# A gather ring of seven slots, the eighth place holding a layer's last query tile

## The chip, the cores and the metric

The program runs on one core of a Trainium2 chip. The metric is the device time of one execution in microseconds (us). Three executions of the kernel before took 3024.59, 3026.86 and 3026.28 us; the median is 3026.28 us.

The engines are named as in the profile: PE is TensorE's matmul, PEld its weight load, DVE is VectorE, ACT is ScalarE, POOL is GpSimd and SP is SyncE. Loads of weights are issued by SP on a DMA queue of its own; gathers of expert rows are issued by POOL on another.

## What is computed

Two blocks run one after the other on 256 tokens of 1024 features. The first block (state-space mixer, pooling mixer, four feed-forward networks) is not touched by the change. The second block has two layers; each layer mixes tokens and then runs a network that picks, for every token, 128 experts (8 heads of 16) out of 16384:

```
def peer_ffn(h, w_pq, sub_keys, expert_down, expert_up):
    ...
        q = (t @ w_pq).reshape(T, PEER_HEADS, 2, PEER_HALF)
        s = jnp.einsum('thpk,hpnk->thpn', q, sub_keys, preferred_element_type=jnp.float32)
        top_s, top_i = lax.top_k(s, PEER_TOPK)
        ...
        gate = jax.nn.softmax(best_s, axis=-1)
        u = expert_down[experts]
        act = jax.nn.gelu(jnp.einsum('td,thkd->thk', t, u, preferred_element_type=jnp.float32),
                          approximate=False)
        wgt = (gate * act).astype(t.dtype)
        vv = expert_up[experts]
        return jnp.einsum('thk,thkd->td', wgt, vv)
```

The query weight `w_pq` of a layer is a matrix of 1024 by 2048; the kernel holds it as eight tiles of 128 partitions by 2048 numbers, one for each head.

## The kernel before

**Units.** The second block is cut into four units of 128 tokens: units 0 and 1 are layer 0, units 2 and 3 are layer 1. A unit has a mix (`mix`: eight tiles of `w_in`, attention, convolution, gating, four tiles of `w_out`, then eight query tiles and the key tile, from which `selection` on DVE finds the experts) and 128 picks. A pick is one expert row for each of the 128 tokens.

**A pick.** `gather(n)` on POOL starts an indirect DMA that brings the down and the up row of each token's expert (8 KB for each partition, 1 MB in all) into slot `n % SLOTS` of the tile `rows`. `expert_dot(n)` on DVE (line 2460) waits for the landing and multiplies the down half with the tokens. `weigh_picks` on ACT applies gelu and gate to two picks at a time and builds a diagonal matrix `diag`. `sum_pick` on PE (line 685, tiles `psum<-rows,diag`) adds the weighted up half in PSUM; for some picks `expert_sum` on DVE does it instead (line 1744, `yacc`). That sum releases the slot: `gather(n)` waits for the sum of pick `n - SLOTS`. The first `SLOTS` gathers wait instead for `wq_used`, the use of a query tile, since unit 0's eight query tiles are loaded into the eight slots of `rows` before any gather is made (four DMAs at line 658).

**The order.** The mix of unit g+1 runs beside the picks of unit g. Each engine has its own instruction stream, written by hand: between the pick work of two picks it runs those steps of the next mix whose number (`mix_slot`, `selection_slot`) is due. An engine works through its stream in order, so a mix step that waits for another engine also holds the pick work behind it.

**Weights.** Tiles of the second block's weights pass through `wring2`, four slots of 1 MB. `plan_tiles` gives each tile its slot at build time: slot 0 holds a layer's key tile, the other three are a ring (two in unit 3 and in the end of unit 2, because the last `w_out` tile of unit 2 is held for unit 3). `load2` on SP waits until the tile that had the slot before has been used (`weights2_used`) and then issues the load. `tile2` on PE waits for the landing. Units 1, 2 and 3 load all eight query tiles through the ring: 24 loads. `WQ_AT` are the places 12 to 19 of the query tiles within a unit, and `UNIT_BASE` the number of a unit's first tile.

Picks, gathers and rows are numbered from 0 in what follows, along the 512 gathers of the run.

Of the kernel before, what the change touches and what calls it, by code (L numbers as in the profile page):

```python
# [12 lines left out]
P = 128  # L13
D = 1024
# [22 lines left out]
NEG = -1e30  # L37
PH, TOPK, KEYS = 8, 16, 128
PICKS = PH * TOPK
SLOTS = 8  # L40
DIAGS = 4
UNITS = 4

# [14 lines left out]
def pe_picks(n):  # L58

    return n - dve_picks(n)  # L60
# [38 lines left out]
RING2 = 4  # L99
SCORED = [(), (), (0, 1), (), (2,), (3,), (4,), (5,), (6,), (7,)]  # L100
WQ_AT, KEYS_AT = list(range(12, 20)), 20
# [10 lines left out]

def plan_tiles():

    tiles, loads, last, at = [], [0] * RING2, [None] * RING2, 0
    ring, held = [1, 2, 3], None
    for g in range(UNITS):
        for i in list(range(12)) + (WQ_AT if g else []) + [KEYS_AT]:
            fresh = True
            if g == 0:  # L120
                slot = i % RING2 if i < 12 else 0
            elif i == KEYS_AT:
                slot, fresh = 0, g == 2
            elif i == HELD and g == 3:
                slot, fresh = held, False
            else:
                slot = ring[at % len(ring)]
                at += 1
                if i == HELD and g == 2:
                    held, at = slot, 0  # L130
                    ring = [ring[(ring.index(slot) + d) % 3] for d in (1, 2)]
            loads[slot] += fresh
            tiles.append((slot, fresh, loads[slot], last[slot]))
            last[slot] = len(tiles) - 1
    return tiles
# [49 lines left out]
def program(nc, A):  # L185
    ctx = ExitStack()
    with ctx:
# [6 lines left out]
        def sem(name):  # L194
            return ctx.enter_context(nc.semaphore(name))
# [33 lines left out]
        AREA = 28640  # L229
        arena = sb("arena", [P, AREA])  # L230
# [73 lines left out]
        def second(name, shape, of, off, size):  # L304

            n = 1
            for d in shape[1:]:
                n *= d
            assert off + n <= size, (name, off, n, size)
            first = starts[of] + 4 * off  # L310
            taken_by.append((name, first, first + 4 * n))
            return nc.alloc_sbuf_tensor_at(name, shape, F32, offset=first)
# [36 lines left out]
        e2 = second("e2", [P, PICKS], "wring", 5 * TILE + 1792, RING * TILE)  # L349
        bias_t = second("bias_t", [P, HEADS, T], "arena", 0, AREA)  # L350
        sgw = second("sgw", [P, 2, 4, P], "arena", 2048, AREA)
        rows = second("rows", [P, SLOTS, 2 * D], "arena", 3072, AREA)
        h2tok = second("h2tok", [P, TT, D], "arena", 19456, AREA)
        yacc = second("yacc", [P, D], "arena", 21504, AREA)
        diag = second("diag", [P, DIAGS, P], "arena", 22528, AREA)
# [92 lines left out]
        sgw_ready = sem("sgw_ready")  # L448
        cw_in = sem("cw_in")
        weights2_in = [sem(f"weights2_in{i}") for i in range(RING2)]  # L450
        weights2_used = sem("weights2_used")
        x_turn_done = sem("x_turn_done")
        x_turned = sem("x_turned")
# [43 lines left out]
        eidx_ready = sem("eidx_ready")  # L497
        row_in = [sem(f"row_in{i}") for i in range(SLOTS)]
        dot_done = sem("dot_done")
# [65 lines left out]
        def bank(b, off=0, n=512):  # L565
            return psum[:, b, off:off + n]
# [20 lines left out]
        @block.sync  # L587
        def _(sp):
            loaded = [0]

            def load(src):

                n = loaded[0]
                loaded[0] += 1
                if n >= RING:
                    sp.wait_ge(weights_consumed, n - RING + 1)
                sp.dma_start(wring[:, n % RING, 0:src.shape[1]], src).then_inc(weights_in[n % RING], 16)

            def load_ffn(n, l, f):
                in_w, down_w = (A[k][l, f] for k in ("ffn_w_in", "ffn_w_down"))  # L600
                for i in range(4):
                    load(in_w[i])
                load(down_w[0])
                load(in_w[4])
                load(in_w[5])
                load(down_w[1])
                first = loaded[0]
                with sp.Fori(0, (FFN_ITERS - 3) // 2, 1) as it:
                    for j in range(6):
                        slot = (first + j) % RING  # L610
                        sp.wait_ge(weights_consumed, it * 6 + (first + j - RING + 1))
                        src = down_w[bass.ds(it * 2 + (2 + j // 3), 1)] if j % 3 == 2 else in_w[bass.ds(it * 4 + (6 + 2 * (j // 3) + j % 3), 1)]
                        sp.dma_start(wring[:, slot, :], src.rearrange("a p n -> (a p) n")).then_inc(weights_in[slot], 16)

                loaded[0] += 6 * ((FFN_ITERS - 3) // 2)
                load(down_w[FFN_ITERS - 1])

            sp.dma_start(cols[:], A["cols"]).then_inc(cols_in, 16)
            for i in range(4):
                load(A["ada_w0"][i])  # L620
            load_ffn(0, 0, 0)
            load_ffn(1, 0, 0)
            for lat in range(2):
                load(A["ssd_w_dt"])
                for i in range(12 if lat else 10):
                    load(A["ssd_w_in"][8 + i])
                for i in range(8 if lat else 0):
                    load(A["ssd_w_in"][i])
            for i in range(8):
                load(A["ssd_w_out"][i])  # L630
            load_ffn(2, 0, 1)
            load_ffn(3, 1, 0)
            load(A["pool_w"])
            load_ffn(4, 1, 1)
            def load2(n, src):

                slot, fresh, _, before = TILES2[n]
                if not fresh:
                    return
                if before is not None:  # L640
                    sp.wait_ge(weights2_used, before + 1)
                else:
                    sp.wait_ge(weights_consumed, max(i for i in range(FIRST_TILES) if i % RING == slot) + 1)
                sp.dma_start(wring2[:, slot, :] if len(src.shape) == 2 else wring2[:, slot, :].rearrange("p (a n) -> p a n", a=4), src) \
                    .then_inc(weights2_in[slot], 16)

            for l in range(2):
                for t in range(TT):
                    n = UNIT_BASE[2 * l + t]
                    for i in range(8):  # L650
                        load2(n + i, A["w_in2"][l, W_IN_ORDER[i]])
                    for i in range(4):
                        load2(n + 8 + i, A["w_out2"][l, i])
                    if l == 0 and t == 0:

                        sp.wait_ge(x_part, 28)
                        for i in range(PH // 2):
                            sp.dma_start(rows[:, 2 * i:2 * i + 2, :], A["peer_wq"][l, 2 * i:2 * i + 2].rearrange("a p n -> p a n")) \
                                .then_inc(weights_in[i], 16)
                    load2(UNIT_BASE[2 * l + t + 1] - 1 if 2 * l + t < 3 else len(TILES2) - 1, A["keys"][l].rearrange("a p n -> p a n"))  # L660
                    for i in range(0 if l == 0 and t == 0 else PH):
                        load2(n + WQ_AT[i], A["peer_wq"][l, i])

            sp.wait_ge(layer_out, 3)
            sp.dma_start(A["out"][0:P, :], xres[:, 0, :]).then_inc(out_stored, 16)
            for half in range(2):
                sp.wait_ge(layer_out, 4 + half)
                sp.dma_start(A["out"][P:2 * P, 512 * half:512 * half + 512], xres[:, 1, 512 * half:512 * half + 512]).then_inc(out_stored, 16)
            sp.wait_ge(out_stored, 48)
# [3 lines left out]
        def _(pe):  # L673
# [393 lines left out]
            def tile2(n):  # L1067

                slot, _, loads, _ = TILES2[n]
                pe.wait_ge(weights2_in[slot], 16 * loads)  # L1070
                return wring2[:, slot, :]

# [148 lines left out]
            def sum_pick(n):  # L1221
# [8 lines left out]
                for half in range(2):  # L1230
                    ins = mm(bank(6 + half), diag[:, i % DIAGS, :], rows[:, n % SLOTS, D + 512 * half:D + 512 * half + 512],
                             k == 0, k == PICKS - 1)
# [8 lines left out]
            last = PICKS * UNITS - 2  # L1241
            for half in range(2):
                for n in (last, last + 1):
                    i = pe_picks(n)
                    pe.wait_ge(diag_ready, i + 1)
                    ins = mm(bank(6 + half), diag[:, i % DIAGS, :], rows[:, n % SLOTS, D + 512 * half:D + 512 * half + 512],
                             False, n == last + 1)
# [479 lines left out]
        def _(dve):  # L1727
# [726 lines left out]
            def expert_dot(n):  # L2454

                t, k = (n // PICKS) % 2, n % PICKS
                if k == 0:
                    dve.wait_ge(h2_ready, n // PICKS + 1)
                dve.wait_ge(row_in[n % SLOTS], 16 * (n // SLOTS + 1))
                v.tensor_tensor_reduce(out=rows[:, n % SLOTS, 0:D], in0=rows[:, n % SLOTS, 0:D], in1=h2tok[:, t, :], scale=1.0, scalar=0.0,  # L2460
                                       op0=ALU.mult, op1=ALU.add, accum_out=dots[:, t, k:k + 1]).then_inc(dot_done, 1)
# [238 lines left out]
```

## Time and profile before

| | us |
|---|---|
| median of three executions | 3026.28 |
| the profiled execution, whole | 3024.28 |
| its span, first to last instruction | 3022.5 |
| first gather issued, last pick read by DVE | 1561.4, 3012.6 |
| PE busy | 2605.1 |
| DVE busy | 2175.0 |
| ACT busy | 1110.1 |
| POOL busy | 735.9 |

The profiled execution lies 2.0 us under the median, and 1.8 us of it lie outside the span. The picks take the second half of the span, from 1561 to 3018 us. The page cuts the span into 40 slices of 75.6 us and gives for each the busy share of the engines and the rate of the DMA engines in GB/s.

### The profile page before, as it was taken

How to read it: one execution, taken by the hardware profiler on the slowest of the kernel's cores; microseconds unless marked ns; L12 is line 12 of the kernel's file. 1: busy time of each engine (PE TensorE's matmuls, PEld its weight loads, DVE VectorE, ACT ScalarE, POOL GpSimd, SP SyncE). 2: the span in 40 equal slices, each digit the busy share in tenths (PEclk: the TensorE clock that was granted, in tenths of full speed). 3: DMA queues.
4: the chain of work that ended last, by engine and by line, in shares of the span. 5: the costliest groups of instructions: out<-in, count | busy, mean ns of one | idle time of the engine just before them, and what ended most of it. 6: DMA issues, size and time to landing. Idle time of an engine off the chain costs nothing.

```text
span 3022.5 us, 33024 instructions
## 1 busy us (share of the span) xinstructions
PE 2605.1 (86%) x11564; PEld 1870.2 (62%) x11564; DVE 2175.0 (72%) x3878; ACT 1110.1 (37%) x2377; POOL 735.9 (24%) x683
## 2 busy tenths in 40 slices
PE   7999999999899999999986887778787788776656
PEld 4888888887788888888872454324553245532212
DVE  6885866737559878778349766896668966689676
ACT  4434334326334443434342343223432244332212
POOL 0000000004101000000014433354334433444553
PEclk9999999999999999999999999899889899988878
DMA  8665973330269789489659999999999999999998
GB/s 329 247 234 217 372 276 129 126 126 29 89 228 375 291 309 369 168 325 368 243 226 410 404 403 422 419 419 421 398 421 419 421 421 387 421 421 422 420 418 346
DMA packets 135698, 973.80 MB, mean 322 GB/s; under 512 B 15230, under 2 KB 15238, under 8 KB 17809
## 3 DMA queue, kind: packets, MB, share of 16 engines
q0 software_dynamic: 91088, 661.23, 53.6%
q1 hardware_dynamic: 43184, 304.92, 26.6%
q10 hardware_dynamic: 1296, 6.04, 0.5%
q8 instruction: 68, 1.11, 0.1%
q14 instruction: 62, 0.50, 0.0%
HBM read 971.07 MB, written 1.06 MB: 322 GB/s over the span
## 4 chain that ended last, share of the span: by engine, by line
PE 50%; DMA 27%; DVE 11%; issue 5%; ACT 4%; POOL 1%; DVEq 0%; ACTq 0%; POOLq 0%
PE psum L685 48%; DMA rows<-in_peer,eidx 27%; DVE rows L2460 2%; PE psum L688 2%; DVE yacc L1744 2%; ACT L1254 1%; DVE arena L1890 1%; DVE arena L1741 1%; POOL rows L2606 1%; ACT dots L1254 1%; ACT diag L1254 0%; DMA arena<-in_ada_t 0%; ACT prob L1254 0%; DVE arena L1888 0%; DVE rep L2241 0%
## 5 line engine op out<-in xcount | busy, mean ns | idle before, releaser
L685 PE MATMUL psum<-rows,diag 128*128 128x512 f32 x1456 | 794.4, 690 | 328.6 <-ACT diag L1254 318.0
L2460 DVE CUSTOM_DVE_ANT_0 rows<-rows,h2tok 128x1024 f32<-128x1024 f32 x512 | 626.5, 1225 | 337.7 <-DMA rows<-in_peer,eidx 330.3
L2606 POOL DMA_INDIRECT rows<-in_peer,eidx x512 | 623.2, 1217 | 919.3 <-PE psum L685 537.4
L685 PEld LDWEIGHTS psum<-rows,diag 128*128 128x128 f32 x1456 | 295.8, 216 | 762.3 <-ACT diag L1254 464.7
L1741 DVE TENSOR_TENSOR wlow<-wring,whigh 128x2048 fp32r<-128x2048 f32 x165 | 377.1, 2290 | 129.8 <-ACT whigh L1254 128.1
L1254 ACT ACTIVATE whigh<-wring 128x2048 fp32r<-128x2048 f32 x165 | 315.5, 1914 | 357.2 <-PE psum L685 316.4
L1254 ACT ACTIVATE dots<-dots 128x2 f32<-128x2 f32 x256 | 52.2, 204 | 884.2 <-DVE dots L2460 884.0
L685 PE MATMUL psum<-whigh,u_hi 128*128 128x512 f32 x880 | 347.7, 395 | 6.3 <-DVE u_lo L1744 6.3
L685 PE MATMUL psum<-wlow,u_hi 128*128 128x512 f32 x880 | 344.0, 391 | 0.0
L685 PE MATMUL psum<-whigh,u_lo 128*128 128x512 f32 x880 | 343.8, 391 | 0.0
L2564 POOL DMA_DIRECT2D arena<-in_ada_t x112 | 59.2, 530 | 931.4 <-DVE stage L1890 644.7
L1890 DVE CUSTOM_DVE_ANT_0 arena<-arena 128x1024 f32<-128x1024 f32 x224 | 265.5, 1218 | 6.9 <-DMA arena<-in_ada_t 6.9
L685 PE MATMUL psum<-hid_hi,whigh 128*128 128x256 f32 x880 | 250.5, 285 | 0.4 <-DVE hid_lo L1741 0.4
L685 PE MATMUL psum<-hid_hi,wlow 128*128 128x256 f32 x880 | 248.9, 283 | 0.0
L685 PE MATMUL psum<-hid_lo,whigh 128*128 128x256 f32 x880 | 248.9, 283 | 0.0
L685 PE MATMUL psum<-wring,u 128*128 128x256 f32 x928 | 215.9, 388 | 13.9 <-DMA wring<-in_peer_wq 7.8
L685 PEld LDWEIGHTS psum<-wring,u 128*128 128x128 f32 x928 | 180.5, 195 | 65.0 <-issue 41.9
L685 PE MATMUL psum<-arena,wring 128*128 128x256 f32 (+1 forms) x912 | 200.5, 380 | 0.0
L685 PEld LDWEIGHTS psum<-whigh,u_hi 128*128 128x128 f32 x880 | 166.1, 189 | 40.9 <-issue 7.8
L685 PEld LDWEIGHTS psum<-arena,wring 128*128 128x128 f32 (+1 forms) x912 | 171.3, 189 | 27.3 <-issue 3.6
L685 PEld LDWEIGHTS psum<-whigh,u_lo 128*128 128x128 f32 x880 | 165.7, 188 | 35.2
L1254 ACT ACTIVATE arena<-psum 128x512 f32<-128x512 f32 (+2 forms) x101 | 61.6, 616 | 340.6 <-PE psum L685 340.6
(282 smaller groups left out, 3519.7 us busy)
## 6 DMA issues: line engine op xcount, KB each, us to landing
arena<-in_ada_t POOLq DMA_DIRECT2D x116, 1024.0 KB, 8.5
wring<-in_ffn_w_in SPq DMA_DIRECT2D x110, 1024.0 KB, 6.9
wring<-in_ffn_w_down SPq DMA_DIRECT2D x55, 1024.0 KB, 6.9
wring<-in_w_in SPq DMA_DIRECT2D x32, 1024.0 KB, 9.0
wring<-in_ssd_w_in SPq DMA_DIRECT2D x30, 1024.0 KB, 4.8
wring<-in_peer_wq SPq DMA_DIRECT2D x24, 1024.0 KB, 9.5
wring<-in_w_out SPq DMA_DIRECT2D x15, 1024.0 KB, 9.1
wring<-in_ssd_w_out SPq DMA_DIRECT2D x8, 1024.0 KB, 4.8
```

The lines of the kernel that those rows point to most:

```text
L685: return nc.tensor.matmul(out, lhsT, rhs, start=start, stop=stop, skip_group_check=shared)
L688: return nc.tensor.transpose(out, in_, ident[0:in_.shape[0], 0:in_.shape[0]])
L1254: return nc.scalar.activation(out, in_, fn, **kw)
L1741: return v.tensor_tensor(out, a, b, op)
L1744: return v.scalar_tensor_tensor(out=out, in0=a, scalar=s, in1=b, op0=op0, op1=op1)
L1890: ins = v.tensor_tensor_reduce(out=w, in0=w, in1=crow[:, ADA_VECTOR[n], :], scale=1.0, scalar=0.0, op0=ALU.mult, op1=ALU.add, accum_out=st ...
L2460: v.tensor_tensor_reduce(out=rows[:, n % SLOTS, 0:D], in0=rows[:, n % SLOTS, 0:D], in1=h2tok[:, t, :], scale=1.0, scalar=0.0, op0=ALU.mult ...
L2564: pool.dma_start(aring[:, a % ADA_RING].rearrange("p a b -> p (a b)"), A["ada_t"][it + 4 * (group + a)]) \
L2606: pool.indirect_dma_start(out=rows[:, n % SLOTS, :], out_offset=None, in_=A[f"peer{u // 2}"], in_offset=bass.IndirectOffsetOnAxis(ap=eidx[ ...
```

## The change

`SLOTS` becomes 7, so a gather waits for the sum of the pick seven places before it, and the first seven gathers wait for `wq_used`. `rows` keeps its size: it has `SLOTS + 1` places, and no gather writes the eighth (`QUERY_SLOT`). Unit 0's eight query tiles are loaded into all eight places as before. Unit 1, of the same layer, reads its last query tile from the eighth place and doesn't load it. Unit 2 loads its last query tile into the eighth place, and unit 3 reads it there. These tiles no longer take a place in the ring of `wring2`, so the later tiles fall on other slots of it.

```diff
@@
-SLOTS = 8
+SLOTS = 7
+QUERY_SLOT = SLOTS
@@ def plan_tiles():
-    tiles, loads, last, at = [], [0] * RING2, [None] * RING2, 0
+    tiles, loads, last, at = [], [0] * (RING2 + 1), [None] * (RING2 + 1), 0
@@
                 slot, fresh = 0, g == 2
+            elif i == WQ_AT[-1]:
+                slot, fresh = RING2, g == 2
             elif i == HELD and g == 3:
@@
-        rows = second("rows", [P, SLOTS, 2 * D], "arena", 3072, AREA)
+        rows = second("rows", [P, SLOTS + 1, 2 * D], "arena", 3072, AREA)
@@
+        last_query_in = sem("last_query_in")
@@ def load2(n, src):
+                if slot == RING2:
+                    sp.dma_start(rows[:, QUERY_SLOT, :], src).then_inc(last_query_in, 16)
+                    return
@@ def tile2(n):
                 slot, _, loads, _ = TILES2[n]
+                if slot == RING2:
+                    if loads:
+                        pe.wait_ge(last_query_in, 16 * loads)
+                    return rows[:, QUERY_SLOT, :]
                 pe.wait_ge(weights2_in[slot], 16 * loads)
```

On SP's queue the loads of units 1 to 3 stand so before (`in_w_in`, `in_w_out`, `in_peer_wq` are the weights in HBM, `wring_75` is the ring `wring2`):

```order
L644 DMA wring_75<-in_w_out 128x2048 [waits weights2_used] x4
L644 DMA wring_75<-in_peer_wq 128x2048 [waits weights2_used] x8
L644 DMA wring_75<-in_w_in 128x2048 [waits weights2_used] x8
L644 DMA wring_75<-in_w_out 128x2048 [waits weights2_used] x4
L644 DMA wring_75<-in_keys 128x4x512 [waits weights2_used]
L644 DMA wring_75<-in_peer_wq 128x2048 [waits weights2_used] x8
L644 DMA wring_75<-in_w_in 128x2048 [waits weights2_used] x8
L644 DMA wring_75<-in_w_out 128x2048 [waits weights2_used] x3
L644 DMA wring_75<-in_peer_wq 128x2048 [waits weights2_used] x8
```

and so after the change:

```order
L651 DMA wring_75<-in_w_out 128x2048 [waits weights2_used] x4
L651 DMA wring_75<-in_peer_wq 128x2048 [waits weights2_used] x7
L651 DMA wring_75<-in_w_in 128x2048 [waits weights2_used] x8
L651 DMA wring_75<-in_w_out 128x2048 [waits weights2_used] x4
L651 DMA wring_75<-in_keys 128x4x512 [waits weights2_used]
L651 DMA wring_75<-in_peer_wq 128x2048 [waits weights2_used] x7
L649 DMA rows<-in_peer_wq 128x2048 [waits weights2_used]
L651 DMA wring_75<-in_w_in 128x2048 [waits weights2_used] x8
L651 DMA wring_75<-in_w_out 128x2048 [waits weights2_used] x3
L651 DMA wring_75<-in_peer_wq 128x2048 [waits weights2_used] x7
```

Units 1 and 3 issue seven query loads instead of eight, and unit 2's eighth goes to `rows`.

On POOL's queue the first gathers stand so before (`wq_used`: a query tile of unit 0 has been used; `row_used_pe` and `row_used_dve`: a slot has been summed; `eidx_ready`: the experts of these picks are known):

```order
L2606 DMA rows<-in_peer,eidx 128x2048 [waits wq_used,eidx_ready]
L2606 DMA rows<-in_peer,eidx 128x2048 [waits wq_used] x7
L2606 DMA rows<-in_peer,eidx 128x2048 [waits row_used_pe] x5
L2606 DMA rows<-in_peer,eidx 128x2048 [waits row_used_dve]
L2606 DMA rows<-in_peer,eidx 128x2048 [waits row_used_pe] x2
```

and so after it:

```order
L2617 DMA rows<-in_peer,eidx 128x2048 [waits wq_used,eidx_ready]
L2617 DMA rows<-in_peer,eidx 128x2048 [waits wq_used] x6
L2617 DMA rows<-in_peer,eidx 128x2048 [waits row_used_pe] x5
L2617 DMA rows<-in_peer,eidx 128x2048 [waits row_used_dve]
L2617 DMA rows<-in_peer,eidx 128x2048 [waits row_used_pe] x3
```

Gather 7 now waits for the sum of pick 0, which gather 8 waited for; every later gather waits for the sum of one pick later than before.

## Rows read from the trace of the kernel before

**Rows 1.** The page: span, DMA rate in 40 slices, chain by engine.

```profile
span 3022.5 us, 33024 instructions
...
GB/s 329 247 234 217 372 276 129 126 126 29 89 228 375 291 309 369 168 325 368 243 226 410 404 403 422 419 419 421 398 421 419 421 421 387 421 421 422 420 418 346
...
PE 50%; DMA 27%; DVE 11%; issue 5%; ACT 4%; POOL 1%; DVEq 0%; ACTq 0%; POOLq 0%
```

**Rows 2.** Stretches: length; PE, PEld, DVE, ACT, POOL busy; PEclk; DMA share; GB/s.

```profile
1561.00:1600.00 39.00, 33.78 (x127) 21.61 (x125) 31.37 (x110) 15.77 (x45) 18.34 (x17) 0.96 0.88 346
1760.00:1800.00 40.00, 31.38 (x120) 17.94 (x118) 28.88 (x49) 23.01 (x61) 12.96 (x13) 0.91 0.97 392
1811.00:1876.00 65.00, 50.97 (x189) 33.60 (x188) 38.81 (x77) 21.11 (x64) 23.90 (x19) 0.92 1.01 422
2520.00:2560.00 40.00, 32.17 (x129) 20.82 (x128) 30.81 (x48) 26.30 (x74) 19.22 (x16) 0.91 0.91 355
2840.00:2960.00 120.00, 68.47 (x97) 21.31 (x96) 87.73 (x121) 23.76 (x97) 69.32 (x50) 0.77 1.01 419
```

**Rows 3.** DMA issues: count, KB of each, median us from issue to landing.

```profile
wring<-in_peer_wq SPq DMA_DIRECT2D x24, 1024.0 KB, 9.5
```

**Rows 4.** DVE's dot of a pick, by line, 2840 to 2960: count, ns, first, last.

```profile
L2460 DVE CUSTOM_DVE_ANT_0 rows<-rows,h2tok x49: 1224/1225/1226, 2839.3 to 2959.5; 128x1024 f32<-128x1024 f32 x49
```

**Rows 5.** Gathers by line: 2840 to 2960; those of 1584.70, 2170.24 and 1961.39.

```profile
DMA to landing us min/median/max: 10.5/12.2/13.5
...
DMA to landing us min/median/max: 5.7/5.7/5.7
...
DMA to landing us min/median/max: 7.2/7.2/7.2
...
DMA to landing us min/median/max: 8.2/8.2/8.2
```

**Rows 6.** Timeline (start, length, operation, [idle before]): gather 8; dot 7.

```profile
1584.70 0.94 POOL L2606 DMA_INDIRECT rows<-in_peer,eidx  x1 [8.21 <-PE psum L685]
...
1588.00 1.22 DVE L2460 CUSTOM_DVE_ANT_0 rows<-rows,h2tok 128x1024 f32<-128x1024 f32 x1
```

**Rows 7.** Timeline: dots 47 and 48 on DVE.

```profile
1693.70 1.23 DVE L2460 CUSTOM_DVE_ANT_0 rows<-rows,h2tok 128x1024 f32<-128x1024 f32 x1 [0.47 <-DMA rows<-in_peer,eidx]
...
1696.05 1.22 DVE L2460 CUSTOM_DVE_ANT_0 rows<-rows,h2tok 128x1024 f32<-128x1024 f32 x1 [0.83 <-DMA rows<-in_peer,eidx]
```

**Rows 8.** Timeline: gather 82 on POOL, dots 81, 82 and 83.

```profile
1796.61 0.94 POOL L2606 DMA_INDIRECT rows<-in_peer,eidx  x1 [5.95 <-PE psum L685]
...
1801.05 1.22 DVE L2460 CUSTOM_DVE_ANT_0 rows<-rows,h2tok 128x1024 f32<-128x1024 f32 x1
...
1803.40 1.25 DVE L2460 CUSTOM_DVE_ANT_0 rows<-rows,h2tok 128x1024 f32<-128x1024 f32 x1
...
1806.14 1.23 DVE L2460 CUSTOM_DVE_ANT_0 rows<-rows,h2tok 128x1024 f32<-128x1024 f32 x1 [1.49 <-DMA rows<-in_peer,eidx]
```

**Rows 9.** Timeline: gather 210 on POOL, dot 209.

```profile
2170.24 1.61 POOL L2606 DMA_INDIRECT rows<-in_peer,eidx  x1 [5.84 <-PE psum L685]
...
2174.95 1.22 DVE L2460 CUSTOM_DVE_ANT_0 rows<-rows,h2tok 128x1024 f32<-128x1024 f32 x1 [1.23 <-DMA rows<-in_peer,eidx]
```

**Rows 10.** Timeline: gather 338 on POOL, dots 337, 338 and 339.

```profile
2546.88 1.32 POOL L2606 DMA_INDIRECT rows<-in_peer,eidx  x1 [7.58 <-PE psum L685]
...
2549.70 1.21 DVE L2460 CUSTOM_DVE_ANT_0 rows<-rows,h2tok 128x1024 f32<-128x1024 f32 x1
...
2552.82 1.23 DVE L2460 CUSTOM_DVE_ANT_0 rows<-rows,h2tok 128x1024 f32<-128x1024 f32 x1 [0.71 <-DMA rows<-in_peer,eidx]
...
2556.38 1.22 DVE L2460 CUSTOM_DVE_ANT_0 rows<-rows,h2tok 128x1024 f32<-128x1024 f32 x1 [2.33 <-DMA rows<-in_peer,eidx]
```

**Rows 11.** Timeline: gather 136, at the start of unit 1's picks.

```profile
1961.39 1.02 POOL L2606 DMA_INDIRECT rows<-in_peer,eidx  x1 [6.14 <-PE psum L685]
```

**Rows 12.** Who waited for whom, whole span: us in total, times, longest.

```profile
PE psum L685 <- DMA wring<-in_peer_wq: 7.8, 6, 2.1
```

## The prediction

> **What bounds the kernel now.** I read the page first. Its chain by engine names PE for 50% and DMA for 27% of the span [rows 1]; PE's share holds the first block, which the change doesn't touch. The second half of the span is the picks, and there the row of DMA rates stands at 398 to 422 GB/s in nearly every slice [rows 1]. Next the table of stretches: with gathers alone (2840 to 2960) the DMA engines are busy for all of the time and move 419 GB/s, while PE is busy for 68.47 of 120 us and DVE for 87.73 [rows 2]. Beside query loads (1811 to 1876) they are full too, at 422 GB/s [rows 2]. So the bytes set the pace of the picks: 49 dots start from 2839.3 to 2959.5 us, or 120.2 / 48 = 2.50 us for a row of 1 MB [rows 4], and 1.0486 MB at 421 GB/s is 2.49 us.
>
> The slots matter by how much work they keep queued. In the saturated stretch a gather lands 12.2 us after its issue; one that is issued when nothing else is under way lands after 5.7 us [rows 5]. The difference, 6.5 us, is queue: some two and a half rows. A slot less takes one row of 2.5 us from it, and 4 us remain, so the steady stretches lose nothing. What I look for is where the queue runs empty already. The stretches show it: 346 GB/s from 1561 to 1600, 392 from 1760 to 1800, 355 from 2520 to 2560 [rows 2]. There POOL waits for PE for 5.8 to 8.2 us before one gather [rows 6, 8 to 10]: all eight slots are full of rows whose sums are held behind a mix step on PE's queue.
>
> **The change part by part.**
>
> *Two loads fewer.* Of 24 query loads of 1024 KB [rows 3] 22 remain. Both lie in stretches where the DMA engines are full [rows 2], so each gives back a row's time: 2 x 2.49 = **-5.0 us**. Nothing hides them; the gathers queued beside them land earlier by as much. The eighth query load of unit 2 only changes its destination and may be issued sooner, since the place was last used a unit ago; its bytes stay. SP moves the next `w_in` loads one ring place ahead: same bytes, no price. PE's wait for its last query tile in units 1 and 3 goes; all six such waits sum to 7.8 us [rows 12]. They stand in stretches where bytes set the pace, so I count them as part of the 5.0 and not beside it.
>
> The page on bandwidth would price the loads otherwise: the Trainium skill, "DMA: Bandwidth & Descriptors", section "Where 436 GB/s comes from", says that between HBM and SBUF the HBM side binds at about 358 GB/s. By that the two loads are worth an estimated 5.9 us; the rows above show 419 to 422 GB/s, so the measurement decides.
>
> *A slot fewer, where the queue runs empty.* Everything behind such a point (POOL's later gathers, then DVE's dots, ACT's weights and PE's sums) comes later by what the queue lacks. The rule of the sum: with seven slots gather n is released by the sum that released n+1, so from the stall on row n lands when its successor did. Where DVE was already waiting for landings afterwards, the loss stays for good.
>
> 1. Start. Gather 7 waited for a query tile; now it waits for the sum of pick 0, as gather 8 did, and is issued at 1584.70 [rows 6]. With the 5.7 us of that very gather [rows 5] it lands at 1590.4. Its dot started at 1588.00 [rows 6]: **+2.4 us**. DVE has no slack to take it back, since DVE itself is nearly full with `selection` until the next point.
> 2. Pick 47. DVE has worked off its landed rows and waits for landings from here on: 0.47 us before dot 47, 0.83 before dot 48 [rows 7]. Row 47 landing with its successor costs 1696.05 - 1693.70 = **+2.4 us**. At the least nothing, if the landed backlog covers it.
> 3. Pick 82 (mix of unit 1). Gather 81 goes out at 1796.61 in 82's place [rows 8] and lands at 1802.3, 1.2 us after the start of its dot before (1801.05). Dot 82 moves by up to 1806.14 - 1803.40 = 2.7 us [rows 8]. I take a row's time, **+2.5 us**, between 1.2 and 2.7.
> 4. Pick 209 (mix of unit 2). Gather 209 goes out at 2170.24 in 210's place [rows 9]; plus 5.7 us it lands at 2175.9, against 2174.95 [rows 9]: **+1.0 us**. In between, gather 210 took 7.2 us there [rows 5], which would give 2.5; at the least 0, if the rows behind catch up.
> 5. Pick 337 (mix of unit 3). Its row lands with 338's, at 2552.82 instead of before 2549.70, so 3.1 us late; dot 338 moves by 2556.38 - 2552.82 = 3.6 [rows 10]. Part of it is the slow first rows after a gap, so I take **+2.5 us**, up to 3.6.
> 6. Starts of units 1 and 2. Gather 135 goes out at 1961.39 in the place of 136 [rows 11] and lands at 1967.1 by the 5.7 us. Row 136 landed 8.2 us after that issue [rows 5], at 1969.6, so row 135, a row's time ahead, at 1967.1 as well: **0**. By the 7.2 us of rows 5 it would be 1.5 us late, and twice, so 0 to 3.0.
>
> No row of before shows a ring of seven; these bounds go by the nearest rows, the gathers that came last out of each stall. Sum of the slots: 2.4 + 2.4 + 2.5 + 1.0 + 2.5 = **+10.8 us**, at the least 2.4 + 0 + 1.2 + 0 + 2.5 = 6.1, at the most 2.4 + 2.4 + 2.7 + 2.5 + 3.6 + 3.0 = 16.6.
>
> *The rest.* Slot numbers of the ring change, and PE's query columns read `rows` instead of the ring: the same matmuls, 0 us. The tail behind the last gather is the same.
>
> **Sum.** +10.8 - 5.0 = **+5.8 us**, between +1.1 and +11.6. On the profiled execution (3024.28 us whole, span 3022.5) that is 3030.1. It lies 2.0 under the median of 3026.28, so the forecast is **3032 us**, between 3027 and 3038. A measurement of this kernel can tell 0.2% from no change, which is 6.05 us: my forecast lies just inside, and half of its own range lies outside.
>
> **The rivals.**
>
> *Seven are enough (R1).* Each stall may end in a wait for rows that DVE still has in hand, or the lead may come back before it is needed. Then only the loads count: 3026.3 - 5.0 = 3021.3. For it speaks the spare of 6.5 us in steady stretches; against it that DVE waits for landings directly behind four of the five points [rows 7 to 10], and that gather 7's dot has no cover. A rule of the Trainium skill stands behind this rival: "DMA: Bandwidth & Descriptors", "Anatomy of one DMA — SWDGE (gpsimd) path", gives a gather on this path 2.0 us fixed plus its bytes at 436 GB/s, an estimated 4.4 us for 1 MB, so that under two rows in flight would keep the engines full. The trace shows 5.7 us for the lone gather, 1.3 more, so the trace doesn't bear the figure out.
>
> *The loads give nothing back (R2, slower).* In the stretch of the query loads PE is busy for 50.97 of 65 us [rows 2] and runs the query columns in its one queue with the sums. If that queue sets when slots come free there, a load fewer leaves the DMA engines idle instead of ahead. Then the slots' cost stands alone: 3026.3 + 10.8 = 3037.1, between 3032 and 3043. It decides as soon as less than 10.8 - 6.05 = 4.75 of the 5.0 us comes back. Against it: the DMA share of 1.01 and 422 GB/s in that stretch [rows 2].
>
> *PE's waits go on top (R3, faster).* If the waits for query tiles end beside the bytes saved, and the slots cost their least: 6.1 - 5.0 - 7.8 = -6.7, or 3019.6. At most two of the six waits can be those of a tile that is no longer loaded, which speaks against it.
>
> That the change doesn't do what it says is excluded by the order of SP's queue above: 22 query loads.
>
> **How the numbers follow.** Forecast 0.57 (0.33 below +6.05 us, 0.24 above), R1 0.13 (0.12 within 0.2%, 0.01 faster), R2 0.23 (0.20 slower, 0.03 within), R3 0.07 (faster). Faster 0.01 + 0.07 = 0.08; within 0.33 + 0.12 + 0.03 = 0.48; slower 0.24 + 0.20 = 0.44. The range reaches from R1's 3021 to 3039, a little past the forecast's upper end and R2's middle; outside lie R3 and R2's upper third, with some of R1's edge.
>
> **What would show it.** In the profile after: 22 query loads and HBM reads lower by 2.1 MB; gather 7 issued near 1584.7, and dot 7 near 1590.4; the steady tail still near 2.50 us for a row, with landings some 2.5 us sooner after issue than 12.2; the rates of the stretches round 1580, 1790 and 2540 lower than now, that of 1811 to 1876 the same. Were a gather's landing in the tail under 7 us, the ring would be too short everywhere, and the loss not a few rows but per cents. Were the dots behind 82, 209 and 337 no later than now against their stall, R1 holds. Were the dots of picks 83 to 128 to show no gain from the missing load, R2.

## The result

The kernel after takes 3035.47 us (median of 15 executions, 3029.59 to 3043.41), the kernel before 3024.62 us beside it (15 executions, 3022.21 to 3026.86). The ratio is 1.0038, with a 95% interval from 1.0031 to 1.0046: slower by 11.5 us, between 9.4 and 13.9. The forecast was +5.8 us with a range of its own from +1.1 to +11.6, so the time lies inside the recorded range, at the forecast's upper edge, and the class that I held likeliest (within 0.2%) is the wrong one. The time itself is missed by 3.5 us (3032 forecast) and the difference by 5.7: the base of the forecast, 3026.28 us from three executions, lay 1.7 above the median of fifteen. That helped by luck.

The profiled execution of after took 3040.23 us, 4.8 more than the median. What its trace shows beyond +11 us is that execution's own, and I lean on it only where other traces agree.

The page of after (to be read beside [rows 1]): the span, the DMA rate in 40 slices, the chain by engine.

```profile
span 3038.5 us, 33021 instructions
...
GB/s 326 247 233 221 371 269 130 123 125 29 104 232 379 275 322 366 162 334 358 262 208 397 396 381 419 412 417 415 400 422 411 421 421 383 409 402 421 421 411 356
...
PE 54%; DMA 23%; DVE 10%; issue 5%; ACT 5%; POOL 1%; DVEq 0%; ACTq 0%; POOLq 0%
```

The best slices of both have 421 or 422 GB/s. Of the slices that fell, three are those with the first stalls: 397, 396 and 381 GB/s in the 22nd to the 24th, 1595 to 1823 us, for 410, 404 and 403. Two others fell by about as much where the prediction put no stall: 409 and 402 for 421 in the 35th and 36th, 2583 to 2735 us. The kernel with the ring alone (below) has 417 in both, so a part of that is this one execution's.

The loads did what the order says. DMA issues of the page (count, KB, us to landing), and the load into `rows` by its line (count, ns, first and last start):

```profile
wring<-in_peer_wq SPq DMA_DIRECT2D x21, 1024.0 KB, 9.7
```

```profile
L649 SPq DMA_DIRECT2D rows<-in_peer_wq x1: 942/942/942, 2262.6 to 2262.6; - x1
```

That is 21 + 1 = 22 loads for 24 [rows 3]. PE's waits for query tiles did not shrink: 9.3 us in six waits for 7.8 [rows 12].

```profile
PE psum L692 <- DMA wring<-in_peer_wq: 9.3, 6, 2.5
```

The first four stretches of [rows 2], and then its last two again, 13 and 15 us later, so that they hold nearly the same picks:

```profile
1561.00:1600.00 39.00, 32.63 (x123) 20.96 (x122) 29.86 (x107) 15.88 (x45) 16.34 (x15) 0.94 0.83 323
1760.00:1800.00 40.00, 32.45 (x135) 19.90 (x134) 28.98 (x49) 18.82 (x54) 13.33 (x13) 0.96 0.95 385
1811.00:1876.00 65.00, 50.01 (x175) 31.49 (x174) 39.76 (x60) 21.42 (x66) 24.34 (x21) 0.89 1.01 418
2520.00:2560.00 40.00, 33.62 (x124) 18.38 (x122) 31.03 (x53) 23.28 (x62) 12.88 (x13) 0.91 0.92 356
...
2533.00:2573.00 40.00, 32.50 (x128) 20.25 (x127) 27.97 (x46) 24.50 (x70) 16.70 (x16) 0.91 0.91 348
...
2855.00:2975.00 120.00, 67.67 (x95) 21.01 (x94) 86.95 (x121) 23.72 (x97) 67.15 (x48) 0.77 1.01 415
```

The start fell from 346 to 323 GB/s, the second from 392 to 385, and the fourth, at its picks' new time, from 355 to 348. The DMA engines stay busy where they were (share 1.01), though at 418 and 415 GB/s for 422 and 419.

In the steady tail (2855 to 2975), DVE's dots and the gathers' landings, to be read beside [rows 4, 5]:

```profile
L2471 DVE CUSTOM_DVE_ANT_0 rows<-rows,h2tok x49: 1224/1226/1227, 2853.9 to 2974.9; 128x1024 f32<-128x1024 f32 x49
```

```profile
DMA to landing us min/median/max: 8.5/9.7/11.0
```

121.0 / 48 = 2.52 us a row, for 2.50, and a gather lands 9.7 us after its issue instead of 12.2: 2.5 us sooner, as forecast.

Now the points where the queue runs empty. Timeline of after: gather 7 and dot 7; gather 81 and dot 81; gather 209 and dot 209; gather 337 and dot 337.

```profile
1584.21 0.94 POOL L2617 DMA_INDIRECT rows<-in_peer,eidx  x1 [11.56 <-PE psum L692]
...
1589.80 1.23 DVE L2471 CUSTOM_DVE_ANT_0 rows<-rows,h2tok 128x1024 f32<-128x1024 f32 x1 [2.32 <-DMA rows<-in_peer,eidx]
...
1804.66 1.96 POOL L2617 DMA_INDIRECT rows<-in_peer,eidx  x1 [8.15 <-PE psum L692]
...
1811.21 1.23 DVE L2471 CUSTOM_DVE_ANT_0 rows<-rows,h2tok 128x1024 f32<-128x1024 f32 x1 [4.28 <-DMA rows<-in_peer,eidx]
...
2180.07 1.03 POOL L2617 DMA_INDIRECT rows<-in_peer,eidx  x1 [6.59 <-PE psum L692]
...
2185.69 1.23 DVE L2471 CUSTOM_DVE_ANT_0 rows<-rows,h2tok 128x1024 f32<-128x1024 f32 x1 [2.79 <-DMA rows<-in_peer,eidx]
...
2557.60 1.70 POOL L2617 DMA_INDIRECT rows<-in_peer,eidx  x1 [7.21 <-PE psum L692]
...
2564.22 1.23 DVE L2471 CUSTOM_DVE_ANT_0 rows<-rows,h2tok 128x1024 f32<-128x1024 f32 x1 [3.36 <-DMA rows<-in_peer,eidx]
```

Gather 7 goes out at 1584.21 (forecast 1584.7) and dot 7 starts at 1589.80 (forecast 1590.4), where it started at 1588.00 [rows 6]. At the other three DVE waits for the first row behind the stall in after, 4.28, 2.79 and 3.36 us. In before the waits there were 1.49 (dot 83), 1.23 (dot 209), 0.71 and 2.33 (dots 338 and 339) [rows 8 to 10]. A slot less brings the hole in the landings a pick or two forward at 82 and 337 and makes it wider.

### The profile page after: what moved, and what is told of

Its sections match the earlier page's. It is cut to its first block, busy times and chain, and to the rows that moved or that the text cites. A ratio compares the mean times of both kernels' runs of the same rounds, so it can differ in the third digit from the quotient of the medians.

```text
span 3038.5 us, 33021 instructions
## 1 busy us (share of the span) xinstructions
PE 2612.4 (86%) x11564; PEld 1869.6 (62%) x11564; DVE 2175.8 (72%) x3878; ACT 1109.7 (37%) x2377; POOL 724.4 (24%) x683
## 4 chain that ended last, share of the span: by engine, by line
PE 54%; DMA 23%; DVE 10%; issue 5%; ACT 5%; POOL 1%; DVEq 0%; ACTq 0%; POOLq 0%
PE psum L692 53%; DMA rows<-in_peer,eidx 21%; DVE rows L2471 2%; PE psum L695 2%; POOL rows L2617 1%; DVE arena L1752 1%; DMA wring<-in_peer_wq 1%; ACT L1265 1%; DVE arena L1901 1%; ACT dots L1265 1%; ACT diag L1265 1%; DVE yacc L1755 1%; DVE rep L2252 1%; DMA arena<-in_ada_t 0%; ACT prob L1265 0%
## 5 line engine op out<-in xcount | busy, mean ns | idle before, releaser
L2617 POOL DMA_INDIRECT rows<-in_peer,eidx x512 | 611.5, 1194 | 947.5 <-PE psum L692 541.3
L692 PE MATMUL psum<-wring,u 128*128 128x256 f32 x880 | 205.2, 389 | 14.2 <-DMA wring<-in_peer_wq 9.3
L692 PEld LDWEIGHTS psum<-wring,u 128*128 128x128 f32 x880 | 171.5, 196 | 63.7 <-issue 41.7
L692 PEld LDWEIGHTS psum<-wlow,u_hi 128*128 128x128 f32 x880 | 166.1, 189 | 33.1
```

The source lines that it names most:

```text
L692: return nc.tensor.matmul(out, lhsT, rhs, start=start, stop=stop, skip_group_check=shared)
L2617: pool.indirect_dma_start(out=rows[:, n % SLOTS, :], out_offset=None, in_=A[f"peer{u // 2}"], in_offset=bass.IndirectOffsetOnAxis(ap=eidx[ ...
```

## The experiments

My theory after the result: the slots cost about 16 us at the places where the queue runs empty, the loads give back 5, and the sizes of the slot terms are what was wrong. The rivals: the loads give nothing back (R2), the loss is spread over all gathers of a shorter ring, or a ring of eight behind a point wins it back. Times are differences from the kernel before by the ratio of the timed runs, with the 95% interval in brackets.

**The ring alone.**

```diff
-SLOTS = 8
+SLOTS = 7
-        rows = second("rows", [P, SLOTS, 2 * D], "arena", 3072, AREA)
+        rows = second("rows", [P, SLOTS + 1, 2 * D], "arena", 3072, AREA)
```

> Only the ring is cut: seven slots, but all 24 query loads go through the weight ring as in the kernel before. Theory: the slot costs what it costs at the points where the queue runs empty, and the two loads give back their bytes. The kernel after is slower than before by 10.9 us in the timed runs; with two loads of 2.5 us more this kernel should be slower than before by about 15.9 us, 14.5 to 16 if only part of the loads' time comes back. Rival R2 (the loads give nothing back): about the same as the kernel after, +10.9 us. By the sizes of the prediction: +10.8, which would leave the kernel after at +5.8.

Measured: 1.0052, +15.7 us [11.5, 20.0], median 3039.09 of 5 runs (3036.04 to 3044.21).

**The loads alone.**

```diff
+            elif i == WQ_AT[-1] and g in (1, 3):
+                slot, fresh = tiles[-1][0], False
             elif i == HELD and g == 3:
```

> Only the loads are cut: eight slots, 22 query loads; units 1 and 3 use the seventh query tile a second time in place of the eighth, so the last head's queries of these units are other numbers than the reference's. Theory: -5.0 us against before (2 x 2.5 us), at the least -3.7 by the dots behind the two missing loads in the trace after. Rival R2: 0. Rival R3 (PE's waits for query tiles go on top): -7 or more.

Measured: 0.9984, -4.8 us [-7.6, -2.1]. The last head of units 1 and 3 picks other experts here; the 512 gathers and their bytes stay. With the ring alone the change adds up: 15.7 - 4.8 = 10.9, against 11.5 measured for both together. R2 falls: the interval excludes 0. The kernel with the ring alone is also 4.2 us over the one with both, though their two intervals overlap. R3 has its -7 at the edge of the interval, but no row for it: PE's waits for query tiles are longer and not gone, 9.3 us in after and 9.8 in this kernel.

**One layer at a time.** These kernels take each gather's place from a list made at build time, and the eighth place leaves and joins it:

```diff
+        if n in JOIN:
+            free.insert(0, (QUERY_SLOT, "query"))
+        slot, before = free.pop(0)
...
+        if n != LEAVE:
+            free.append((slot, n))
+JOIN, LEAVE = {114: UNIT_BASE[1] + WQ_AT[-1]}, None
```

That line is layer 0's, with `SLOTS` 7; layer 1's joins at 370 and leaves behind the row of gather 223, with `SLOTS` 8.

> Seven slots only until gather 114, when unit 1 has used the held query tile; from there the eighth place is a slot again. One load fewer (unit 1's), unit 2 and 3 load all eight. Theory (the loss is fixed at each point and stays): the points at the start, 47, 64 and 82 cost 10.2 us in the trace after, the load gives back 2.5: +7.7 us against before. Rival (the loss is spread evenly over all gathers of a shorter ring): 114/512 of 15.9 is 3.5, less 2.5: +1.0 us. Rival (a ring of eight wins the lost lead back later): under +4 us.

Measured: 1.0017, +5.1 us [2.4, 7.9].

> Eight slots, but from gather 231 to 369 the eighth place holds the query tile of layer 1: unit 2 loads it there, unit 3 reads it. One load fewer (unit 3's). Theory (fixed loss at each point): the start of unit 2 costs 1.0 us and the stall at pick 337 2.5 us in the trace after, the load gives back 2.5: +1.0 us against before. Rival R2 (the load gives nothing back): +3.5. Rival (spread evenly): 139/512 of 15.9 is 4.3, less 2.5: +1.8 us.

Measured: 1.0018, +5.4 us [2.7, 8.2]: more than the +1.0 expected, and more than an even spread gives. The halves together make 10.5 of the 11.5. An even spread falls, with +1.0 and +1.8 below both intervals. Nor does a ring of eight win the loss back: in its trace the dots of the first kernel are 6.7 us behind at pick 128 and 6.0 at pick 511, and only 0.7 of that is regained after its eighth slot has come back, most of it round pick 210. Counting 2.4 us for each load, the slots cost 7.5 us up to gather 114 (forecast 2.4 + 2.4 + 2.5 = 7.3) and 7.8 from 231 to 369 (forecast 2.5).

**Single places.** The same list, all 24 loads: `LEAVE, JOIN` of 223, 300 (start of unit 2), 295, 370 (pick 337) and 55, 114 (pick 82), and a ring of seven up to gather 29 (start).

> All 24 query loads; eight slots, but seven from gather 231 to 299, round the start of unit 2, and eight again from 300. Together with the next kernel it splits the slot cost of layer 1, which is 7.6 us by the kernel that holds only layer 1's tile (+5.2 us against before, and 2.4 us of load given back). Theory by the dots of that kernel's trace: +0.5 to +1.0 us. By the sizes of the prediction: 0 to +1.5. Rival (the mis-sized term is the start of unit 2): +4 us or more.

Measured: 1.0004, +1.2 us [-1.5, 3.9].

> All 24 query loads; eight slots, but seven from gather 303 to 369, round the stall of unit 3's mix at pick 337, and eight again from 370. Theory by the dots of the trace with only layer 1's tile held: +4.5 us, so that the stall is the mis-sized term. By the sizes of the prediction: +2.5 us, at most 3.6. Rival (a ring that is eight again wins it back): 0.

Measured: 1.0013, +3.9 us [1.2, 6.7].

> All 24 query loads; seven slots only up to gather 29, eight from gather 30. Theory: the start costs what dot 8 shows in the traces with seven slots, +1.6 to 1.9 us, and that stays to the end, since DVE has no slack behind it. By the size of the prediction: +2.4. Rival (the backlog behind it hides it): 0.

Measured: 1.0013, +3.9 us [1.2, 6.7].

> All 24 query loads; seven slots from gather 63 to 113, round the stall of unit 1's mix at pick 82, and eight before and after. Theory by the traces with seven slots: +2.8 to 3.4 us. By the size of the prediction: +2.5, between 1.2 and 2.7. Rival (won back behind the stall): 0. With the start and the 7.5 us of all points up to gather 114 it leaves pick 47's share.

Measured: 1.0006, +1.8 us [-0.9, 4.5].

The timed runs can't tell these places apart: the intervals are wider than the terms. The start and pick 337 cost something (no 0 in the interval). The two windows of layer 1 make 5.1 us together, against 7.8 for the whole window; the intervals overlap. The start of unit 2 is not the term that was missed by 4 us.

**A slot less again.**

```diff
-SLOTS = 7
-QUERY_SLOT = SLOTS
+SLOTS = 6
+QUERY_SLOT = 7
```

> Six slots, and the held query tiles as in the kernel after (22 loads; one place of rows lies idle): the suspected cost a second time. Theory (each point where the queue runs empty costs again what the ring lacks, the steady tail has 1.5 us of spare left): the slots cost 15.7 us for the first, so about twice that less the loads' 4.8, +27 us against before, and dots 404 to 504 still at 2.50 us a row. Rival (the steady stretches are touched too): 512 rows lose something each, +40 us or more. Rival (only the first slot costs): +11 to +15.

Measured: 1.0422, +127.7 us [123.4, 132.2]. My theory falls here, and with it the sentence of the prediction that 4 us of queue remain in the steady stretches; the rival by which the steady stretches are touched holds. The stretch, the dots, the landings, and what POOL waits for, of the kernel with six slots, 2840 to 2960:

```profile
2840.00:2960.00 120.00, 80.92 (x124) 29.04 (x123) 79.36 (x164) 26.25 (x97) 51.75 (x41) 0.73 0.95 362
```

```profile
L2471 DVE CUSTOM_DVE_ANT_0 rows<-rows,h2tok x41: 1212/1225/1226, 2841.3 to 2956.7; 128x1024 f32<-128x1024 f32 x41
```

```profile
DMA to landing us min/median/max: 6.2/9.0/11.4
```

```profile
POOL rows L2617 <- PE psum L692: 60.5, 30, 6.4
```

Rows come every 115.4 / 40 = 2.89 us at 362 GB/s, and POOL waits 60.5 us for sums. So a slot's own round here takes 6 x 2.89 = 17.3 us: 9.0 from issue to landing, and the other 8.3 until the row is read, weighed, summed and the slot issued again. That second part is much the same in the other rings: 8 x 2.50 - 12.2 = 7.8 us with eight slots and 7 x 2.52 - 9.7 = 7.9 with seven; what shrank is the landing. At the 2.50 us that the bytes of a row take [rows 4] seven slots give a round 17.5 us, eight 20.0. By this estimate a ring of seven has 0.2 us to spare and one of eight 2.7. I had taken the 5.7 us of a lone gather [rows 5] for the floor of a landing; beside other gathers the median is still 9.0 us in a ring of six.

The Trainium skill, "DMA: Bandwidth & Descriptors", section "Anatomy of one DMA — SWDGE (gpsimd) path", gives a DMA on this path 2.0 us fixed plus its bytes at 436 GB/s; by the 4.4 us that R1 estimated from it six slots would do (4.4 + 8.3 = 12.7 for 15.0 us). The 9.0 us measured here decide against it. The 5.7 us of the lone gather would have let six do as well (14.0 us), so it is the landing beside other gathers that counts.

**The stall itself.** The first kernel puts the steps of the out-norm and those behind it (29 to 48) a pick or two later, with eight slots; the second does so with the change; the third moves only the out-norm's own steps and the `w_out` columns. Shown is the third's edit on PE; DVE's and ACT's steps move alike:

```diff
-                    yield mix_slot(g, 29 if half else 33)
+                    yield mix_slot(g, 31 if half else 35)
...
-                    yield mix_slot(g, 35 + 2 * i)
+                    yield mix_slot(g, (37, 38, 40, 41)[i])
```

> Eight slots and 24 loads as before, but the mix steps of the out-norm (DVE's reciprocals, ACT's scaling, PE's transposes and the w_out columns, steps 29 to 48) are each put one or two picks later, so that DVE waits less for ACT's roots at picks 75, 203 and 331 and holds fewer dots and sums. Theory: the stalls at picks 82, 209 and 337 shrink; the DMA engines lose some 3 us round 1780 and 6 us round 2540 in the kernel before, so -3 us, between -9 and 0. Rival (the stall only moves to the next step): 0 or slower.

Measured: 0.9992, -2.4 us [-5.1, +0.3].

> The changed kernel (seven slots, held query tile) with the same later mix steps as the kernel sent beside it. Theory (a slot less costs where a mix step holds the sums): its distance to that kernel is less than the +10.9 us between the kernels after and before, about +6, since the points at 82, 209 and 337 are over half of the slot cost. Rival (the ring of seven loses the same wherever the steps stand): +11 us against that kernel.

Measured: 1.0023, +7.0 us [4.2, 9.7], so 9.4 above the kernel beside it; the expected 6 was missed, and the rival's 11 is nearer.

> Eight slots and 24 loads; only the steps of the out-norm are put later (DVE's 29, 30, 32 to 31, 32, 33; ACT's 29, 31, 32, 34 to 31, 33, 34, 36; PE's 29, 33 to 31, 35 and the w_out columns to 37, 38, 40, 41), the steps behind them stay, which the kernel with all steps later had moved too; there ACT's waits for PE before the query tiles rose from 34.7 to 82.9 us. Theory (the stalls shrink and nothing is given back behind them): -4 us against before, as the picks of that kernel's trace show against their own start. Rival (the stall moves to the steps behind): 0 or slower.

Measured: 0.9994, -1.8 us [-4.5, +0.9].

With eight slots the stretch round pick 82 is mended. The stretch 1740 to 1810 of the kernel before and of the first of these, whose picks started 5.5 us later:

```profile
1740.00:1810.00 70.00, 57.86 (x215) 36.28 (x216) 49.92 (x81) 35.50 (x99) 26.60 (x23) 0.90 0.98 401
```

```profile
1740.00:1810.00 70.00, 54.72 (x202) 32.16 (x201) 50.92 (x85) 34.64 (x97) 26.09 (x22) 0.94 1.01 414
```

Who waited for whom from 1561 us on (us in total, times, longest), DVE for ACT's roots, in the kernel before and in the first of these:

```profile
DVE ostat L2424 <- ACT ostat L1254: 8.6, 2, 4.8
...
DVE ostat L2436 <- ACT ostat L1254: 2.7, 3, 1.0
```

```profile
DVE ostat L2436 <- ACT ostat L1254: 2.6, 3, 0.9
```

The rate rose from 401 to 414 GB/s (414 as well from 1745.5 to 1815.5, the same picks), and the waits at line 2424 are gone. The time moved by less than the runs can tell, with eight slots in either version. So neither is shown to beat the kernel before, though both beat the kernel after. The slot's cost stays: against before, the dots of the first gain 2.9 us from pick 72 to 114, and those of the second gain 0.1, with a load less there, which I count at the 1.8 of the kernel with the loads alone (below). So a slot less is 2.9 - 0.1 + 1.8 = 4.6 us there, not less than the 3.1 without the move (below). So the waits that the move takes away are not what the slot's cost hangs on; what else holds the sums there stays open.

## Why the prediction was right, and where it was wrong

**Each place, by the traces.** One timed difference is too coarse for single places, but the traces of all kernels have the start of each dot. The table gives by how much the dots fall back against the kernel before within a stretch of picks (the difference at its end less that at its start), for each trace with seven slots there, and the mean of those that have eight slots there and the same loads. The ends of a stretch are picks round which the differences stand still, as far as there are such; inside a stall they jump by several us from one pick to the next. The last column is the seven's less the eight's.

| picks | forecast | traces with seven slots | eight slots, mean | cost |
|---|---|---|---|---|
| 0 to 40 (start) | 2.4 | 3.3, 1.7, 1.5, 2.3 | 0.1 | 2.1 |
| 40 to 74 (pick 47) | 2.4 | 3.6, 2.1, 2.6 | 0.2 | 2.5 |
| 74 to 114 (pick 82), all loads | 2.5 | 3.1, 3.0 | -0.1 | 3.1 |
| the same, unit 1's load gone | 2.5 | 1.3, 1.2 | -1.8 | 3.1 |
| 120 to 150 (start of unit 1) | 0 | 0.8, 0.8 | 0.1 | 0.7 |
| 203 to 245 (pick 209) | 1.0 | 1.6, 0.8 | -0.7 | 1.8 |
| 248 to 300 (start of unit 2) | 0 | 0.2, -0.1, 0.5, -0.1 | 0.2 | -0.1 |
| 330 to 352 (pick 337) | 2.5 | 2.5, 1.9, 4.0, 1.9 | 0.2 | 2.3 |

(The first value of a row is the kernel after where it stands there, but in the row with all loads the ring alone; of the kernels with a changed list only those count that have seven slots in nearly the whole stretch.)

Gather 81 of the kernel with the ring alone, on POOL, to be read beside [rows 8]:

```profile
1800.89 0.94 POOL L2606 DMA_INDIRECT rows<-in_peer,eidx  x1 [6.46 <-PE psum L685]
```

- *Two loads fewer, -5.0.* Right: -4.8 timed. In the dots, the kernel with the loads alone gains 1.8 us from 74 to 114 and 2.6 from 352 to 400. In the first of these the kernel after and that of layer 0 gain as much against the ring alone (1.8 and 1.9). In the second the kernel with only layer 1's tile gains 2.0 us and the kernel after loses 2.1; that stretch (2610 to 2750 us) lies mostly in the two slices that fell without a forecast stall. I take that for its own execution's, which isn't shown.
- *Start, pick 47, pick 209, starts of units 1 and 2, pick 337.* The sizes are right to 0.8 us each. The reason held at the start: gather 7 and dot 7 stand where they were put. With the ring alone row 40 lands 4.9 us late and its dot starts 1.3 us late, and the rest comes out behind pick 44, where DVE has used up what it had in hand.
- *Pick 82, +2.5 (1.2 to 2.7).* A little low: 3.1, with all loads and without unit 1's. I let gather 81 go out in the time of gather 82. Where only the ring differs, POOL waits 6.46 us for PE before it instead of 5.95 [rows 8], so the sum that releases it comes 0.5 us later by itself, which no step of mine held. The kernels with seven slots up to gather 114 and round pick 82 have 6.45. The 8.15 us of the kernel after stand in its trace alone, and what they cost beyond the others' is made up by pick 114.
- *Sum of the slots, +10.8.* By the traces 2.1 + 2.5 + 3.1 + 0.7 + 1.8 - 0.1 + 2.3 = 12.4 us, and 15.7 [11.5, 20.0] by the timed runs of the ring alone. This sum is the term that was too small. The places account for 1.6 us of that; the 3.3 between traces and timed runs have no place. The traced execution of the ring alone was the shortest of its five (3036.04), 3 us under their median. By the timed runs the slots cost 7.8 us between gathers 231 and 369. From pick 224 to 374 the dots of the two kernels that hold layer 1's tile fall back by 4.0 and 3.6 us while the kernel with the loads alone gains 1.6, so 5.6 and 5.2 go to the slot; the ring alone falls back by 1.6, those with eight slots and all loads by 0.7. So part of it may come with the held tile, which also moves later weight tiles to other places of `wring2`, or from single executions. No run separates these, and it stays open.
- *The steady stretches lose nothing.* True: from pick 400 to 511 the dots of the ring alone take 0.0 us longer than before's and those of after 0.8 less. But the reason was wrong, and the conclusion held by luck: by the estimate above seven slots have 0.2 us of a round to spare and not the 4 us that I gave. Where the wide scatter of after comes from (13.8 us between its runs, 4.7 for before) stays open.

**The rivals.** R1 (seven are enough) falls by the ring alone. R2 falls by the loads alone. R3 falls with PE's waits of 9.3 us, and with the slots' cost, which it took at its least. I put the chance of slower (0.44) below that of no change since the sum stood near the middle of its bounds, and these were taken place by place from a trace with eight slots, with the release of each row as it stands there.

## What to carry to other kernels

To judge a ring's depth, don't hold the queue against the landing of a lone transfer: work out a slot's whole round (issue to landing with others under way, plus the time until it is released) and compare it with depth times the pace. Here seven slots left a few tenths of a microsecond, and the next slot taken cost by the row, not by the stall: from seven to six it was over seven times what it was from eight to seven. Bytes saved in a saturated stretch came back in full as far as the runs can tell (4.8 us [2.1, 7.6] of 5.0), so the price of the buffer that saves them is the number to work on. When single traces are compared place by place, both ends of a stretch must lie where the traces run evenly: with the end at pick 108 instead of 114 the same traces would give pick 82 about 1 us more.

## What the runs showed that I had not expected

- From eight slots to seven the cost is 15.7 us, from seven to six (at the same loads) 127.7 - 11.5 = 116 us, with PE, DVE and the DMA engines all below full in the steady tail (80.92, 79.36 of 120 us, share 0.95).
- The gather's landing still had a median of 9.0 us in the steady tail of a ring of six, though a lone one lands in 5.5 us. DMA to landing of after's gather 7, issued at 1584.21:

```profile
DMA to landing us min/median/max: 5.5/5.5/5.5
```

- The first dot starts anywhere from 1566.6 to 1573.4 us in the traces of the kernels whose steps up to there are the same. Two single profiles can't be compared to better than some 7 us unless the picks are measured from their own first dot.
